# Feed-forward gates as seven quarter products, with the features' sums on VectorE

## The chip, the cores and the metric

The kernel runs on one core of a Trainium2 chip. The metric is the device time of one execution in microseconds; a profile by the hardware profiler lies beside it. Engines are TensorE (PE, weight loads PEld), VectorE (DVE), ScalarE (ACT), GpSimd (POOL) and SyncE (SP), which issues the loads of weights.

## The reference

A residual stream x of 512 tokens by 1024 features passes through four mixers (forgetting attention, retention, a sparse attention, a differential attention); the first two are each followed by a SwiGLU feed-forward network. All values are fp32. What matters here:

```
D_MODEL = 1024
SEQ = 512
D_FF = -(-8 * D_MODEL // (3 * 256)) * 256        # 2816

def swiglu(h, w_in, w_out):
    gu = h @ w_in
    return (jax.nn.silu(gu[..., :D_FF]) * gu[..., D_FF:]) @ w_out

for i in range(DEPTH):                           # 2
    ...
    h = rmsnorm(x, norm_ffn[i])
    x = x + swiglu(h, ffn_w_in[i], ffn_w_out[i])
```

## The kernel before

**Precision.** Each fp32 operand is kept as a high and a low part that TensorE takes at its fast fp32 setting; a product is three matmuls (high x high, high x low, low x high). Normalized features stand transposed in `HTh` and `HTl` (8 rows of 128 features, 512 tokens). Weights come from HBM as loads of 512 KB into four `raw` slots (SyncE, in the order of the list `LOADS`); a *split* makes `wh` (a ScalarE copy, `act_split`, L1751) and `wl = raw - wh` (VectorE, `dve_split`, L2488). A split piece of 1024 columns is a *chunk*; there are five `wh`/`wl` pairs, so that chunk n+5 can be split only when TensorE has used up chunk n, and every engine's program names its splits in that order, between its other work.

**The feed-forward network** (`pe_ffn`, `act_ffn`, `dve_ffn`, i = 0 and 1). The 2816 hidden features go in six groups, `FFG`: group 0 of 256, groups 1 to 5 of 512. TensorE's order is gate 0, up 0, then for g = 1 to 5: gate g, up g, down g-1, and last down 5. *Gate g* and *up g* are plain products (`pe_product`, L959): 4 chunks, in each 4 banks (128 hidden features each) x 2 rows of features x 3 matmuls of 128x128 weights against 512 tokens. Only gate 0 goes by halves of 256 tokens (`pe_by_half`, L1143). Banks of PSUM are taken in fours in turn (`banks4`). ScalarE takes the gate's banks through SiLU into `sg` (L1933), VectorE multiplies the up banks with them into `pr` (`take_up`, L2823), ScalarE casts that to `ah` (L1942), VectorE makes `al = pr - ah` (`rest`, L2831).

**Down 1 to 4** are done by Winograd's form of Strassen's scheme (`pe_seven`, L1052): seven products of quarters instead of eight, each quarter 256 rows of weights by 512 columns against 256 tokens. VectorE makes four sums of the activations (`sums`, L2837 to L2843) and four of the weights (`dve_sum`, L2538, in the order of `SEVEN`: T1, T2 and T3 right after the split of B11, T4 after that of B21), and takes 14 banks out as they end (`evict`, L2858 and L2866). The retention mixer's gates (`pe_unit`, L1092) are done in a variant, with the steps `UNIT_STEPS`: there a bank that has one product is copied by ScalarE into another bank (*seed*, L2113), and TensorE adds the next product onto the copy, so that the sums of products are mostly made in PSUM. Their sums of features are made by GpSimd.

Three engines wait on each other by counting semaphores; a table (`Tally`) resolves every wait to the count of the event that it names. A wait at the head of an engine holds all that is behind it.

```
UNIT = ("B11", "T1", "T2", "B21", "T3", "B22", "T4")
UNIT_STEPS = (("X", "A11"), ("Z", "S1"), ("Y", "S2"), ("X", "A12"), ("Y", "S3"), ("W", "S4"), ("Z", "A22"))
```

Of the kernel before, what the change touches and what calls it, by code (L numbers as in the profile page):

```python
# [14 lines left out]
S = 512  # L15
D = 1024
# [77 lines left out]
def weight_chunks():  # L94
# [22 lines left out]
    def seven(name, r0, rows, halves):  # L117
        first, n = len(loads), len(chunks)
        where = {q: first + k for k, q in enumerate(QUADS)}
        last = {q: n + SEVEN.index(HELD[q]) for q in QUADS}  # L120
        for q in QUADS:
            loads.append((name, r0 + rows * (int(q[1]) - 1), rows // 128, (halves[int(q[2]) - 1],), last[q], slot()))
        for form in SEVEN:
            chunks.append((rows // 128, halves[0][1], where, form, n))
# [6 lines left out]
    def ffn(i):  # L131
        def gate_up(g):
            c0, n = FFG[g]
            block8(f"ffi{i}", (c0, n))
            block8(f"ffi{i}", (FF + c0, n))
# [157 lines left out]
def memory(nc, ctx, I, C, out, scratch, kept):  # L293
# [50 lines left out]
    def ffn():  # L344
        f = Memory()
        f.ah, f.al = [sb(stack, "ah", [128, 4, S], F32R) for _ in range(2)], [sb(stack, "al", [128, 4, S], F32R) for _ in range(2)]
        f.sg, f.pr = sb(stack, "sg", [128, 4, S]), sb(stack, "pr", [128, 4, S])
        f.s = {form: [(sb(stack, "sh", [128, 2, 256], F32R), sb(stack, "sl", [128, 2, 256], F32R)) for _ in range(2)]
               for form in ("S1", "S2", "S4")}
        f.kept, f.form = [sb(stack, "kept", [128, 2, S]) for _ in range(2)], sb(stack, "form", [128, 1024])  # L350
        return f

    with ExitStack() as stack:
        M.ffn = [ffn()]
        M.norm["n2"] = norm_rows(stack)
        b = M.bias = Memory()
        b.tab, b.rv = sb(stack, "tab", [33, 16]), sb(stack, "rv", [16, 1024])
        b.oh = M.ffn[0].kept[1][0:33, :, :].rearrange("p r c -> p (r c)")
# [25 lines left out]
    with ExitStack() as stack:  # L384
# [4 lines left out]
        M.norm["n4"] = sb(stack, "gain", [128, D]), M.form, sb(stack, "cells", [128, 4, 8])  # L389
# [245 lines left out]
def pool_program(pool, T, M):  # L635
# [18 lines left out]
    pool_gain(pool, T, M, "fin", I["final_norm"], "ret")  # L654
    pool_gain(pool, T, M, "n4", I["norm_pre_2"][0], "ret")
# [82 lines left out]
def pool_forms(pool, T, M):  # L738
# [28 lines left out]
    step("S4", 2, s4, l(1, 0), ALU.add)  # L767

# [521 lines left out]
def pe_ffn(pe, T, M, i, late, closes):  # L1290
    at, up, f, ready, h_ = T.at, T.up, M.ffn[i], turned(late[0]), halves(M)

    def gate(g):
        n, a, b = FFG[g][1], f"gate{i}{g}", f"up{i}{g}"
        if g == 0:
            pe_by_half(pe, T, M, a, ready, dve_frees("act_silu", a), late)
        else:
            pe_product(pe, T, M, a, "F", 8, h_, ready, n, dve_frees("act_silu", a))
        pe_product(pe, T, M, b, "F", 8, h_, ready, n, dve_frees("dve_up", b))

    def down(g):
        def operand(k):
            return f.ah[g % 2][:, k, :], f.al[g % 2][:, k, :]
# [619 lines left out]
def act_ffn(act, T, M, i, late):  # L1923
    at, up, f = T.at, T.up, M.ffn[i]

    def take_gate(g):
        def take(o):
            if g < 2:
                stage_begins(act, T, ("fox", "ret")[i])
            if g and o < FFG[g - 1][1] // 128:  # L1930
                act.wait_ge(*at("dve_up", (f"up{i}{g - 1}", o)))
            act.wait_ge(*at("pe_product", (f"gate{i}{g}", o)))
            act.do.activation(f.sg[:, o, :], M.bank[T.bank[f"gate{i}{g}"][o]][:, :], ACT.Silu).then_inc(*up("act_silu", (f"gate{i}{g}", o)))  # L1933
        return take

    def take_up(g):
        def take(o):
            act.wait_ge(*at("dve_up", (f"up{i}{g}", o)))
            if g >= 2:
                act.wait_ge(*at("pe_product", down_end(i, g - 2)))  # L1940
            n = S // 2 if g in SEVENS and o < 2 else S
            act.do.activation(f.ah[g % 2][:, o, 0:n], f.pr[:, o, 0:n], ACT.Copy).then_inc(*up("act_ah", (i, g, o)))  # L1942
        return take

    def high(g, form):
        act.wait_ge(*at("dve_sum", (i, g, form)))
        act.do.activation(seven_form(f, g, form)[0], seven_sum(f, form), ACT.Copy).then_inc(*up("act_s", (i, g, form)))

# [7 lines left out]
    act_product(act, T, M, 2, 2, take_up(0))  # L1956
    for g in range(1, 6):
        take = take_gate(g)
        for c in range(4):
            if c == 3:  # L1960
                for o in range(4):
                    take(o)
# [4 lines left out]
        act_product(act, T, M, 4, 4, take_up(g))  # L1967
# [555 lines left out]
def dve_sum(dve, T, M, n, form):  # L2523
# [10 lines left out]
    if form == "T2" and dve.formed is not None:  # L2534
        dve.wait_ge(*T.at("dve_lo", dve.formed + SEVEN.index("T2")))
# [266 lines left out]
def dve_ffn(dve, T, M, i, late):  # L2802
# [7 lines left out]
    def take_up(g):  # L2810
        def take(o):
# [16 lines left out]
    def rest(g, o):  # L2828
        n = S // 2 if g in SEVENS and o < 2 else S
        dve.wait_ge(*at("act_ah", (i, g, o)))  # L2830
        dve.do.tensor_tensor(f.al[g % 2][:, o, 0:n], f.pr[:, o, 0:n], f.ah[g % 2][:, o, 0:n].bitcast(F32), ALU.subtract).then_inc(  # L2831
# [55 lines left out]

    for t in late[1]:
# [3 lines left out]
    dve_split(dve, T, M)  # L2892
    dve_split(dve, T, M)
    dve_product(dve, T, M, 2, 2, take_up(0))
    for g in range(1, 6):
        for c in range(4):
            dve_split(dve, T, M)
            if g - 1 in SEVENS:
                if c == 0:
                    for o in range(4):  # L2900
                        rest(g - 1, o)
                    sums(g - 1)
                else:
                    for form in (("S1", "S3"), ("S2", "S4"), ())[c - 1]:
                        low(g - 1, form)
        dve_product(dve, T, M, 4, 4, take_up(g))
# [10 lines left out]
    if i == 0:  # L2917
# [14 lines left out]
        dve_turn(dve, T, M, "n2", 0)  # L2932
        scale(1)
# [667 lines left out]
```

## Time and profile before

| | |
|---|---|
| median of 3 runs | 2005.05 us (2004.34 to 2005.12) |
| the profiled execution, its own time | 2004.02 us |
| its span | 2002.7 us |
| TensorE busy, matmuls | 1980.7 us (99%), 9877 |
| VectorE busy | 1189.3 us (59%), 2281 instructions |
| ScalarE busy | 824.1 us (41%), 1513 instructions |
| GpSimd busy | 337.1 us (17%), 436 instructions |
| mean of the DMA | 95 GB/s |

How to read it: a matmul's duration in the trace overlaps the next one's, since they are pipelined; the distance between two starts says what one costs. Engine shares are means over a span with many stages. The two networks run from about 249 to 603 us and from about 1001 to 1355 us of the span.

### The profile page before, as it was taken

The numbers are of one execution on the slowest core, as the hardware profiler recorded it, in microseconds if no ns is written. First come the engines' busy times: TensorE is split into PE (matmuls) and PEld (weight loads), VectorE is DVE, ScalarE is ACT, GpSimd is POOL, SyncE is SP. The second block draws the span as 40 slices with busy tenths as digits, with TensorE's granted clock in tenths as the row PEclk, the third lists the DMA queues.
The fourth block names the chain that finished last, engine by engine and source line by source line (L and its number), as shares of the span: only waits on it lengthen the run. The fifth ranks groups of instructions, "written<-read, shape, count | busy, mean of one in ns | idle before, by whom it ended". The sixth has DMA issues, their size and how long they took to land.

```text
span 2002.7 us, 26523 instructions
## 1 busy us (share of the span) xinstructions
PE 1980.7 (99%) x9877; PEld 1610.6 (80%) x9877; DVE 1189.3 (59%) x2281; ACT 824.1 (41%) x1513; POOL 337.1 (17%) x436
## 2 busy tenths in 40 slices
PE   9999999999999999999999999999999999999998
PEld 6888888888888886688888888888887888877776
DVE  5438445665674476777545665686536774635555
ACT  5226333333333224553333333344326784435462
POOL 1103110000001450000010000013003774212331
PEclk9999999999999999999999999999999999999999
DMA  5320143322335320243243322335421103423212
GB/s 175 106 95 22 55 134 97 98 85 84 116 95 189 95 85 32 79 142 116 64 137 102 98 86 83 116 95 175 129 90 56 34 23 116 119 83 100 73 50 84
DMA packets 98017, 190.99 MB, mean 95 GB/s; under 512 B 8504, under 2 KB 16736, under 8 KB 97762
## 3 DMA queue, kind: packets, MB, share of 16 engines
q1 hardware_dynamic: 90162, 163.31, 26.5%
q0 software_dynamic: 7456, 25.46, 3.9%
q8 instruction: 80, 1.31, 0.3%
q10 hardware_dynamic: 272, 0.52, 0.1%
q14 instruction: 47, 0.39, 0.1%
HBM read 182.91 MB, written 6.36 MB: 95 GB/s over the span
## 4 chain that ended last, share of the span: by engine, by line
PE 92%; DVE 4%; ACT 2%; issue 2%; DMA 1%; POOL 0%; SPq 0%; DVEq 0%; ACTq 0%; POOLq 0%
PE bank L959 49%; PE bank L1015 9%; PE bank L1052 8%; PE bank L1092 6%; PE bank L1623 4%; PE bank L1545 2%; PE bank L1522 2%; PE bank L1513 1%; PE bank L1379 1%; PE bank L1514 1%; PE bank L1143 1%; PE bank L1361 1%; PE bank L1637 1%; PE bank L1173 1%; PE bank L1660 1%
## 5 line engine op out<-in xcount | busy, mean ns | idle before, releaser
L2488 DVE TENSOR_TENSOR wl<-raw,wh 128x1024 fp32r<-128x1024 f32 x314 | 391.1, 1252 | 553.9 <-ACT wh L1751 552.9
L1751 ACT ACTIVATE wh<-raw 128x1024 fp32r<-128x1024 f32 x314 | 330.3, 1057 | 640.3 <-PE bank L959 511.2
L959 PE MATMUL bank<-hTh,wh 128*128 128x512 f32 x1184 | 460.9, 389 | 0.2 <-issue 0.2
L959 PE MATMUL bank<-hTl,wh 128*128 128x512 f32 x1184 | 460.7, 389 | 0.0
L959 PE MATMUL bank<-hTh,wl 128*128 128x512 f32 x1184 | 460.6, 389 | 0.0
L959 PEld LDWEIGHTS bank<-hTh,wh 128*128 128x128 f32 x1184 | 222.3, 188 | 46.8 <-issue 0.3
L959 PEld LDWEIGHTS bank<-hTh,wl 128*128 128x128 f32 x1184 | 222.3, 188 | 46.2
L959 PEld LDWEIGHTS bank<-hTl,wh 128*128 128x128 f32 x1184 | 222.3, 188 | 45.7
L611 POOL TENSOR_SCALAR cells<-cells 128x1 f32<-128x1 f32 x32 | 14.5, 452 | 721.7 <-ACT junk L1790 721.4
L1015 PE MATMUL bank<-wh,hTh 128*128 128x512 f32 x240 | 96.3, 401 | 3.0 <-DVE hTl L2606 1.4
L1015 PE MATMUL bank<-wh,hTl 128*128 128x512 f32 x240 | 94.4, 393 | 0.0
L1015 PE MATMUL bank<-wl,hTh 128*128 128x512 f32 x240 | 94.2, 392 | 0.0
L959 PE MATMUL bank<-wh,hTh 128*128 128x512 f32 x208 | 81.3, 391 | 0.0
L959 PE MATMUL bank<-wl,hTh 128*128 128x512 f32 x208 | 81.0, 389 | 0.0
L959 PE MATMUL bank<-wh,hTl 128*128 128x512 f32 x208 | 81.0, 389 | 0.0
L2627 DVE TENSOR_TENSOR x<-x,bank 128x512 f32<-128x512 f32 x72 | 48.1, 685 | 21.9 <-PE bank L1015 10.6
L1790 ACT ACTIVATE junk<-x 128x512 f32<-128x512 f32 x48 | 30.3, 632 | 68.9 <-DVE x L2627 61.6
L1015 PEld LDWEIGHTS bank<-wh,hTh 128*128 128x128 f32 x240 | 45.6, 190 | 14.0 <-issue 2.6
L1015 PEld LDWEIGHTS bank<-wh,hTl 128*128 128x128 f32 x240 | 45.5, 190 | 9.8
L1015 PEld LDWEIGHTS bank<-wl,hTh 128*128 128x128 f32 x240 | 45.7, 190 | 8.9
L1623 PE MATMUL bank<-hTh,wh 128*128 128x512 f32 x128 | 52.6, 411 | 0.0
L2866 DVE TENSOR_TENSOR x<-x,bank 128x512 f32<-128x512 f32 x80 | 51.1, 681 | 0.0
(472 smaller groups left out, 3800.6 us busy)
## 6 DMA issues: line engine op xcount, KB each, us to landing
raw<-in_ffn_w_in SPq DMA_DIRECT2D x88, 512.0 KB, 3.7
raw<-in_ffn_w_out SPq DMA_DIRECT2D x44, 512.0 KB, 3.7
raw<-in_ret_w_in SPq DMA_DIRECT2D x36, 512.0 KB, 3.9
raw<-in_diff_w_in SPq DMA_DIRECT2D x32, 512.0 KB, 3.8
raw<-in_fox_w_in SPq DMA_DIRECT2D x23, 512.0 KB, 3.8
raw<-in_nsa_w_in SPq DMA_DIRECT2D x20, 512.0 KB, 3.6
raw<-in_ret_w_out SPq DMA_DIRECT2D x16, 512.0 KB, 3.7
raw<-in_fox_w_out SPq DMA_DIRECT2D x8, 512.0 KB, 3.6
```

The lines of the kernel that those rows point to most:

```text
L959: i = pe.do.matmul(dst, x, y, start=first and k == 0 and q == 0, stop=stop)
L1015: i = pe.do.matmul(M.bank[bs[o]][:, :], x, y, start=cc == 0 and k == 0 and q == 0, stop=cc == each - 1 and end)
L1052: i = pe.do.matmul(M.bank[b][:, :], x, y, start=where not in seen and k == 0 and q == 0, stop=end, skip_group_check=True)
L1092: i = pe.do.matmul(M.bank[b][:, :], a, w[:, k, :], start=j < 2 and c == 0 and k == 0 and q == 0, stop=end, skip_group_check=True)
L1522: t = pe.do.transpose(M.bank[b][:, k * 128:k * 128 + 128], buf[:, k * 128:k * 128 + 128], M.ident[:, :])
L1545: m = pe.do.matmul(M.bank[b][64 * par:64 * par + 64, i * 128:i * 128 + 128], a.V[:, j, br * 256 + g * 64:br * 256 + g * 64 + 64], a.pT[(n ...
L1623: i = pe.do.matmul(M.bank[b][:, :], x, y, start=kk == 0 and q == 0, stop=c == 3 and end)
L1751: act.do.activation(M.hl[n % HL_SLOTS][0][:, 0:src.shape[1]], src, ACT.Copy).then_inc(*T.up("act_hi", n))
L1790: act.do.activation(junk[:, :], src, ACT.Square, scale=1 / 32, accum_out=cells[:, t, half:half + 1]).then_inc(*T.up("act_sum", (norm, t, h ...
L2488: dve.do.tensor_tensor(wl[:, 0:m], src, wh[:, 0:m].bitcast(F32), ALU.subtract).then_inc(*T.up("dve_lo", n))
L2627: dve.do.tensor_tensor(xs, xs, M.bank[T.bank[tag][o]][:, :], ALU.add).then_inc(*T.up("dve_x", (tag, o)))
L2866: dve.do.tensor_tensor(xs, xs, src, ALU.add).then_inc(*up("dve_seven", (tag, j, r)))
```

## The change

Gates of groups 2 to 5 in both networks become seven products of quarters, by `UNIT_STEPS` (`pe_gate`): a quarter is 512 rows of weights by 256 hidden features, against 256 tokens. A product is 2 banks' halves x 4 rows x 3 = 24 matmuls of 256 columns into one bank (its two halves of 256). Gate 1 stays plain. What goes with it:

- Weights of such a gate are loaded as four quarters and split as seven chunks in the order of `UNIT`; four subtractions on VectorE make T1 to T4 from them (`dve_sum`), in the `form` buffer and the slots.
- S1 to S4 of the features are made once a network, by VectorE, in groups 0 and 1: ten additions or subtractions (`feature_sums`, `late_sums`), four ScalarE casts and four VectorE subtractions (`feature`). They are kept in `xs`.
- In each such gate ScalarE makes three seeds (`seed`), keeps the fifth product in an SBUF tile (`keep`), and takes SiLU of four quarters (`silu`): two from PSUM, two from `sg`, after VectorE has added the kept product to a bank (`join`).
- `ah`, `al` and the sums' halves have one buffer where they had two (group 5 apart), so the casts of group g-1 move from the up stage of g-1 (ScalarE) and the first gate chunk of g (VectorE) into the gate stage of g. Sums of activations come at the end of that gate stage; the lows S1 and S3, S2 and S4 come with the first two up chunks.
- The gain of the norm n4 is loaded (GpSimd's queue) after gate 5 of network 1; `rv` lies in `xn`.

```diff
+            if g < 2:
+                block8(f"ffi{i}", (c0, n))
+            else:
+                seven(f"ffi{i}", 0, 512, ((c0, 256), (c0 + 256, 256)), UNIT)
             block8(f"ffi{i}", (FF + c0, n))
...
+    pool.wait_ge(*at("pe_product", ("gate15", 6)))
     pool_gain(pool, T, M, "n4", I["norm_pre_2"][0], "ret")
...
+def pe_gate(pe, T, M, i, tag, ready):
+    at, four = T.at, pe.banks4()
+    banks = T.bank[tag] = dict(zip("YWXZ", four))
+    T.bank[tag, "free"] = {where: list(pe.free[banks[where]]) for where in "YW"}
+    for j, (where, form) in enumerate(UNIT_STEPS):
+        n, b = pe.use, banks[where]
+        pe.use += 1
+        wh, wl, nk = chunk_views(M, n)
+        h, l = ffn_form(M, i, form)
+        if form[0] == "S":
+            pe.wait_ge(*at("act_xs", (i, form)))
+            pe.wait_ge(*at("dve_xs", (i, form)))
...
+        if j < 2:
+            pe_bank(pe, T, b)
+        else:
+            pe.wait_ge(*at("act_seed", (tag, {2: "Y", 3: "Y", 4: "W", 5: "W", 6: "Z"}[j])))
+        pe_weights(pe, T, n)
+        for r in range(2):
+            for k in range(nk):
+                x, y = wh[:, k, r * 128:r * 128 + 128], wl[:, k, r * 128:r * 128 + 128]
+                for q, (a, w) in enumerate([(x, h), (x, l), (y, h)]):
+                    m = pe.do.matmul(M.bank[b][:, r * 256:r * 256 + 256], a, w[:, k, :], start=j < 2 and r == 0 and k == 0 and q == 0,
+                                     stop=r == 1 and k == nk - 1 and q == 2, skip_group_check=True)
+        m.then_inc(*T.up("pe_product", (tag, j), ("chunk", n)))
...
+    def seed(g, to, of, j):
+        tag = f"gate{i}{g}"
+        bank = T.bank[tag]
+        act.wait_ge(*at("pe_product", (tag, j)))
...
+        act.do.activation(M.bank[bank[to]][:, :], M.bank[bank[of]][:, :], ACT.Copy).then_inc(*up("act_seed", (tag, to)))
...
-        act_product(act, T, M, 4, 4, take_up(g))
...
+    def join(g, q):
+        tag = f"gate{i}{g}"
+        dve.wait_ge(*at("pe_product", (tag, 4 if q == "C22" else 5)))
+        dve.wait_ge(*at("act_seed", (tag, "p5")))
+        src = M.bank[T.bank[tag]["Y" if q == "C22" else "W"]][:, :]
...
+        for j in range(7 if g > 1 else 0):
+            dve_split(dve, T, M)
+            if j < 4:
+                rest(g - 1, j)
+            if j == 4:
+                join(g, "C22")
+            if j == 5:
+                join(g, "C12")
+        if g > 1:
+            sums(g - 1)
```

**VectorE in the down stage of group 1** (network 0), the first five products. `kept` and `x` take the banks out, `wl` is a split, L2538 before and L2669 after are subtractions of weight quarters. Before:

```order
L2858 COPY kept_72<-bank1 128x512 [waits s_pe_product]
L2488 TENSOR_TENSOR wl_19<-raw_15,wh_18 128x1024 [waits s_act_hi]
L2866 TENSOR_TENSOR x_8<-x_8,bank2 128x512 [waits s_dve_x,s_pe_product]
L2866 TENSOR_TENSOR x_8<-x_8,bank3 128x512 [waits s_dve_x,s_pe_product]
L2488 TENSOR_TENSOR wl_21<-raw_16,wh_20 128x1024 [waits s_act_hi]
```

After:

```order
L2999 TENSOR_TENSOR x_8<-x_8,bank4 128x512 [waits s_dve_x,s_pe_product]
L2999 TENSOR_TENSOR x_8<-x_8,bank5 128x512 [waits s_dve_x,s_pe_product]
L2619 TENSOR_TENSOR wl_19<-raw_17,wh_18 128x1024 [waits s_act_hi]
L2669 TENSOR_TENSOR raw_17<-raw_14,raw_17 128x1024 [waits s_dve_lo,s_raw3,s_raw0]
L2669 TENSOR_TENSOR form_113<-raw_15,raw_17 128x1024 [waits s_dve_form,s_raw1]
L2669 TENSOR_TENSOR raw_14<-raw_15,raw_14 128x1024 [waits s_dve_form]
L2999 TENSOR_TENSOR x_8<-x_8,bank0 128x512 [waits s_dve_seven,s_pe_product]
L2999 TENSOR_TENSOR x_8<-x_8,bank1 128x512 [waits s_dve_seven,s_pe_product]
L2619 TENSOR_TENSOR wl_21<-raw_17,wh_20 128x1024 [waits s_act_hi]
```

Three subtractions for the next gate now stand between the evictions of the third and the fourth product of a down stage; before there was one split alone between two pairs of evictions all the way.

**ScalarE in the gate stage of group 2.** `wh` is a split; before, there were four splits, casts of sums and, at the end, four SiLUs of banks:

```order
L1751 ACTIVATE wh_24<-raw_15 128x1024 [waits s_pe_product,s_raw1]
L1947 ACTIVATE sh_66<-pr_59 128x512 [waits s_dve_sum]
L1947 ACTIVATE sh_70<-pr_59 128x512 [waits s_dve_sum]
L1751 ACTIVATE wh_26<-raw_16 128x1024 [waits s_pe_product,s_raw2]
L1933 ACTIVATE sg_58<-bank0 128x512 [waits s_pe_product]
L1933 ACTIVATE sg_58<-bank1 128x512 [waits s_pe_product]
```

After, from the second product on (L2009 casts, L2029 seeds, L2047 is SiLU):

```order
L1817 ACTIVATE wh_24<-raw_16 128x1024 [waits s_dve_form]
L2009 ACTIVATE ah_57<-pr_60 128x256 [waits s_dve_up]
L2029 ACTIVATE bank1<-bank0 128x512 [waits s_dve_x,s_pe_product]
L1817 ACTIVATE wh_26<-raw_17 128x1024 [waits s_raw3]
L2009 ACTIVATE ah_57<-pr_60 128x512 [waits s_dve_up]
L2047 ACTIVATE sg_59<-bank2 128x2x256 [waits s_pe_product]
L1817 ACTIVATE wh_18<-raw_14 128x1024 [waits s_raw0]
L2009 ACTIVATE ah_57<-pr_60 128x512 [waits s_dve_up]
L2029 ACTIVATE bank3<-bank0 128x512 [waits s_act_seed,s_pe_product]
L1817 ACTIVATE wh_20<-raw_15 128x1024 [waits s_raw1]
```

Each product now has a seed or a SiLU, a split and a cast behind it on ScalarE, in turn.

## Rows read from the trace of the kernel before

**Rows 1.** The page: busy us by engine; the granted clock in 40 slices
```profile
PE 1980.7 (99%) x9877; PEld 1610.6 (80%) x9877; DVE 1189.3 (59%) x2281; ACT 824.1 (41%) x1513; POOL 337.1 (17%) x436
...
PEclk9999999999999999999999999999999999999999
```
**Rows 2.** The page: chain that ended last, by engine
```profile
PE 92%; DVE 4%; ACT 2%; issue 2%; DMA 1%; POOL 0%; SPq 0%; DVEq 0%; ACTq 0%; POOLq 0%
```
**Rows 3.** Windows gate 3, up 3, down 2: length, PE, PEld, DVE, ACT, POOL, clock
```profile
392.62:414.39 21.77, 21.77 (x98) 18.01 (x97) 13.07 (x18) 8.24 (x11) 0.00 (x0) 1.00 0.39 122
414.39:436.16 21.77, 21.77 (x98) 18.04 (x97) 11.17 (x11) 5.37 (x7) 0.00 (x0) 1.00 0.10 29
436.16:455.43 19.27, 19.27 (x86) 15.82 (x85) 16.65 (x22) 8.77 (x10) 0.00 (x0) 1.00 0.56 161
```
**Rows 4.** Timeline of PE in gate 3, two starts 36 matmuls apart
```profile
409.72 0.39 PE L959 MATMUL bank<-hTh,wh 128*128 128x512 f32 x1
...
417.88 0.39 PE L959 MATMUL bank<-hTh,wh 128*128 128x512 f32 x1
```
**Rows 5.** Timeline of PE in gate 0, 256 columns, last two 57 apart
```profile
254.90 0.36 PE L1143 MATMUL bank<-hTh,wh 128*128 128x256 f32 x1
255.10 0.28 PE L1143 MATMUL bank<-hTl,wh 128*128 128x256 f32 x1
...
261.93 0.28 PE L1143 MATMUL bank<-hTl,wh 128*128 128x256 f32 x1
```
**Rows 6.** Line L1092, the retention gates: durations, and idle before them
```profile
L1092 PE MATMUL bank<-wh,hTh x96: 389/389/803, 737.2 to 905.8; 128*128 128x512 f32 x96
...
  issue: 0.7, 3
```
**Rows 7.** Line L1143: weight loads, ns min/median/max
```profile
L1143 PEld LDWEIGHTS bank<-hTh,wh x64: 188/192/192, 249.5 to 1014.2; 128*128 128x128 f32 x64
```
**Rows 8.** Timeline of DVE in down 2: start, us, idle before
```profile
448.58 1.23 DVE L2488 TENSOR_TENSOR wl<-raw,wh 128x1024 fp32r<-128x1024 f32 x1 [0.32 <-ACT wh L1751]
449.72 1.28 DVE L2861 TENSOR_TENSOR kept<-kept,bank 128x512 f32<-128x512 f32 x2
451.32 1.23 DVE L2488 TENSOR_TENSOR wl<-raw,wh 128x1024 fp32r<-128x1024 f32 x1 [0.33 <-ACT wh L1751]
```
**Rows 9.** Timeline of DVE in gate 3 and up 3: sums and splits
```profile
403.37 0.69 DVE L2839 TENSOR_TENSOR pr<-pr 128x512 f32<-128x512 f32 x1
...
416.25 1.23 DVE L2488 TENSOR_TENSOR wl<-raw,wh 128x1024 fp32r<-128x1024 f32 x1 [3.44 <-ACT wh L1751]
417.97 1.23 DVE L2538 TENSOR_TENSOR raw<-raw 128x1024 f32<-128x1024 f32 x1 [0.48 <-DVE wl L2488]
...
421.70 1.22 DVE L2488 TENSOR_TENSOR wl<-form,wh 128x1024 fp32r<-128x1024 f32 x1
...
432.15 1.23 DVE L2488 TENSOR_TENSOR wl<-raw,wh 128x1024 fp32r<-128x1024 f32 x1 [4.27 <-ACT wh L1751]
...
434.62 2.51 DVE L2823 TENSOR_TENSOR pr<-bank,sg 128x512 f32<-128x512 f32 x4
```
**Rows 10.** Timeline of ACT in down 2
```profile
450.23 1.06 ACT L1751 ACTIVATE wh<-raw 128x1024 fp32r<-128x1024 f32 x1 [1.68 <-PE bank L1052]
```
**Rows 11.** Line L2831, the lows of activations: ns min/median/max
```profile
L2831 DVE TENSOR_TENSOR al<-pr,ah x44: 418/684/693, 271.9 to 1331.4; 128x512 fp32r<-128x512 f32 x28, 128x256 fp32r<-128x256 f32 x16
```
**Rows 12.** Lines L2113 (seeds) and L1933 (SiLU): ns min/median/max
```profile
L2113 ACT ACTIVATE bank<-bank x18: 580/582/599, 742.3 to 894.0; 128x512 f32<-128x512 f32 x18
...
L1933 ACT ACTIVATE sg<-bank x44: 593/598/602, 262.3 to 1290.3; 128x512 f32<-128x512 f32 x44
```
**Rows 13.** Timeline of DVE in gate 1: a split, idle before it
```profile
285.31 1.23 DVE L2488 TENSOR_TENSOR wl<-raw,wh 128x1024 fp32r<-128x1024 f32 x1 [4.21 <-ACT wh L1751]
```
**Rows 14.** The page, DMA issues: KB each, us to landing
```profile
raw<-in_ffn_w_in SPq DMA_DIRECT2D x88, 512.0 KB, 3.7
```
**Rows 15.** Timeline of DVE in network 1, while POOL works
```profile
1021.54 2.12 DVE L2488 TENSOR_TENSOR wl<-raw,wh 128x1024 fp32r<-128x1024 f32 x1 [3.81 <-ACT wh L1751]
```

More of the change, by code:

```diff
@@ L115, in unit, with seven @@
                 chunks.append((2, 512, where[c], form, (n, c)))
-    def seven(name, r0, rows, halves):
+    def seven(name, r0, rows, halves, order=SEVEN):
         first, n = len(loads), len(chunks)
         where = {q: first + k for k, q in enumerate(QUADS)}
-        last = {q: n + SEVEN.index(HELD[q]) for q in QUADS}
+        last = {q: n + order.index(HELD[q]) for q in QUADS}
         for q in QUADS:
             loads.append((name, r0 + rows * (int(q[1]) - 1), rows // 128, (halves[int(q[2]) - 1],), last[q], slot()))
-        for form in SEVEN:
+        for form in order:
             chunks.append((rows // 128, halves[0][1], where, form, n))
@@ L388, in memory @@
         M.norm["fin"] = norm_rows(stack)
-        M.norm["n4"] = sb(stack, "gain", [128, D]), M.form, sb(stack, "cells", [128, 4, 8])
+        M.ffn[1].p5 = M.norm["fin"][1]
+        M.norm["n4"] = M.ffn[1].late_gain, M.form, sb(stack, "cells", [128, 4, 8])
     with ExitStack() as hold:
@@ L1955, in act_ffn @@
     act_split(act, T, M)
-    act_product(act, T, M, 2, 2, take_up(0))
-    for g in range(1, 6):
-        take = take_gate(g)
+    feature("S1")
+    act_split(act, T, M)
+    feature("S2")
+    for o in range(2):
+        take_up(0)(o)
+    act_split(act, T, M)
+    for g in range(1, 6):
+        if g == 1:
+            for c in range(4):
+                if c == 3:
+                    for o in range(4):
+                        take_gate(1)(o)
+                act_split(act, T, M)
+                if c in (1, 2):
+                    feature(("S3", "S4")[c - 1])
+        for j in range(7 if g > 1 else 0):
+            if j == 0:
+                seed(g, "Y", "X", 0)
+            if j == 1:
+                keep(g)
+            if j == 2:
+                seed(g, "W", "Y", 2)
+            if j == 3:
+                silu(g, "C11")
+            if j == 4:
+                seed(g, "Z", "Y", 4)
+            if j == 5:
+                silu(g, "C22")
+            if j == 6:
+                silu(g, "C12")
+            act_split(act, T, M)
+            if j < 4:
+                take_up(g - 1)(j)
+        if g > 1:
+            silu(g, "C21")
         for c in range(4):
-            if c == 3:
+            if c == 3 and g == 5:
                 for o in range(4):
-                    take(o)
+                    take_up(5)(o)
             act_split(act, T, M)
```

156 lines of the change are left out of this document (127 added, 29 removed).

## The prediction

> **What bounds the kernel now.** I read the page first. TensorE is busy 1980.7 of 2002.7 us and its granted clock stands at 9 tenths or more in every slice [rows 1]; the chain that ended last is 92% TensorE [rows 2]. So the question is how many microseconds of TensorE work the change removes, and whether a new wait gives them back. Next I read one round of the feed-forward network by stretches: gate 21.77, up 21.77, down 19.27 us, with TensorE busy through all of each, VectorE busy 13.07, 11.17 and 16.65, ScalarE 8.24, 5.37 and 8.77, the granted clock 1.00, which is the level of 2.4 GHz [rows 3]. Nothing ever makes TensorE wait there. The reader should see two things: every microsecond off the matmuls counts in full, and VectorE has its smallest margin in the down stage (16.65 of 19.27).
>
> **What TensorE loses and gains.** A busy time in the page overlaps the next, so the price of a matmul is the distance between starts. 512 columns: 36 steps from 409.72 to 417.88, 0.2267 us each [rows 4]. The first gate of each network already has 256 columns, in the form that the new product uses (weights stationary, features moving, hi/lo in threes): 57 steps from 255.10 to 261.93, 0.1198 us each [rows 5]. The half-wide matmul thus costs 53% of the wide one, not 50%.
> - Removed, per gate of groups 2 to 5: 4 chunks x 4 banks x 2 rows x 3 = 96 matmuls x 0.2267 = 21.77 us (the gate stretch has just this length [rows 3]).
> - Added: 7 products x 2 x 4 x 3 = 168 matmuls x 0.1198 = 20.13 us.
> - Gain 1.64 us a gate, x 8 gates (4 groups, 2 networks) = 13.1 us. At plainly seven eighths of the work the gain would be 21.77/8 = 2.72 a gate, 21.8 in all; the price of the narrow matmul eats 8.7 of that.
>
> The six borders between products inside a gate have semaphore waits. The retention gates in the kernel before are built the same way (seeded banks, waits at each product) and cost TensorE 0.7 us of issue time in all three units together [rows 6]; the lower bound is 0. The upper bound is the first step after transposes, 0.20 instead of 0.12 [rows 5]: 7 x 0.08 x 8 = 4.5 us. I take 0, the nearer kin, and keep 4.5 for the range.
>
> The Trainium skill (TensorE: Matmul & The Clock Gate, The mechanism) says that a weight load overlaps matmuls in flight only where their row groups differ; here all rows are used. That speaks against a change that adds 576 loads. The trace disagrees: loads of 188 to 192 ns [rows 7] stand under starts 120 ns apart [rows 5], so they do overlap; unhidden, the 72 more loads would cost 13.5 us a gate. The same page (Back-to-back issue gap) gives N/2.4 + 2.5 ns, that is 109 and 216 ns: by it the gate would go from 20.7 to 18.3 us and the kernel would gain 19 us. The rows read 120 and 227, and the measurement decides.
>
> **What the others get, and what hides it.** VectorE, per gate: 3 more splits, 4 subtractions of weight quarters, 2 joins. A split holds it 1.14 us (448.58 to 449.72), a pair of evictions 1.27 with its wait, 1.20 without [rows 8]. First split with its three subtractions: 416.25 to 421.70 = 5.45 us; split with the fourth: 432.15 to 434.62 = 2.47 [rows 9]. In busy time 3 x 1.23 + 4 x 1.23 + 2 x 0.68 = 10 us a round: 40.9 becomes 50.9 of 61.2. Enough on average, so order decides. The weights are split five chunks ahead, so the gate's first quarter and its three subtractions come in the down stage before it, which then holds 16.65 + 4.9 = 21.6 us of work in 19.27.
>
> I walk VectorE through that stage, zero at TensorE's start, product j ending at 2.75(j+1), ScalarE's half of a split done 1.3 us later (the split of 451.32 starts 1.09 after ScalarE's at 450.23 [rows 8, 10]). j=0 and 1: as before, done at 7.97. j=2: evictions to 9.2, split with subtractions 9.58 to 15.03 (product 3 has ended at 11.0: now VectorE is late). j=3: to 17.35. j=4: first eviction done 17.95, second 18.55, split 19.7. j=5: split with the fourth subtraction to 23.4. j=6: 25.7. The next gate's first product goes into the bank that the first eviction of j=4 frees: 17.95 against 19.27, **1.3 us to spare**. That is the tightest place. Its second bank is free at 18.55 against 22.1; its fifth chunk is split at 25.7 against 30.8. Inside the down stage banks are reused three products later (eviction of product 2 done at 9.2, wanted at 13.7).
>
> Gate stage, 2.87 us a product: VectorE has one split (1.14) and one cast (0.42 or 0.68 [rows 11]) or join a product, about 1.8 of 2.87, so the lateness with which it enters is gone by the fifth product. ScalarE has 7 splits x 1.06 + 3 seeds x 0.58 + 1 kept copy + 4 SiLU x 0.6 + 4 casts = some 14 of 20.1 us [rows 10, 12]. A seed waits for its product and is wanted when the next has ended: 2.87 - 0.25 - 0.58 = about 2.0 us to spare, if ScalarE isn't held by a split of a form; the last form that it needs then (T4) is there at 23.4, before the gate's second product ends at 25.0. At the end of this stage VectorE has three more subtractions with their split and the four sums of activations: it starts on them some 3 us after TensorE's last product and needs 5.45 + 4 x 0.7 [rows 9] = 8.3 us; the down stage wants the results 21.8 us after that product. In the up stage VectorE idles 4.2 us of each 5.44 where it has only splits [rows 13].
>
> Feature sums: 10 additions and 4 lows of 1024 columns, about 14 x 1.3 = 18 us a network, in the plain groups 0 and 1, where VectorE waits 4.2 us in 5.4 [rows 13] and the first use is 55 us off. Cost nothing; without that cover 18 x 2 = 36 us. Loads: same bytes, four slots. The third quarter's load can start when its slot's split is done at 5.2, lands 3.7 us later [rows 14], wanted at 12.3. Hidden. The norm gain that now comes late lands in an up stage; while GpSimd works, VectorE's split took 2.12 instead of 1.23 [rows 15]: once 0.9 us, hidden. Removed waits: none that TensorE had.
>
> **Sum.** The profiled execution took 2004.02 us (span 2002.7): 2004.0 - 13.1 = 1990.9. The median of the runs is 1.0 above the profiled one: **1992 us**.
>
> **Rivals.**
> - *Borders and seeds cost something* (chance 0.14). For: every product now waits for ScalarE within 2.9 us, where the retention unit had 5.4. Against: [rows 6]. 0.1 us on 6 borders x 8 up to 1 us a gate: 5 to 8 us back, 1997 to 2000.
> - *VectorE becomes the bound* (0.05, the slower side). Place: the eviction of product 4 of a down stage, 6 times (groups 3 to 5). For: 21.6 us of work in 19.27. Against: 1.3 us to spare by my walk. If the 5.3 us of subtractions all showed but the 1.3, 6 x 4.0 = 24 us: 2004 - 13 + 24 = 2015. It decides from 13.1 / 6 = 2.2 us of lateness a stage, that is when VectorE is 3.5 us later than I walk it.
> - *The narrow matmul isn't worth it* (0.07, within 0.2%). At 21.77/168 = 0.1296 us the gain is nothing; the three S-forms read new buffers that no row shows. For: 0.2 instead of 0.12 after a switch. Against: 57 steps in a row at 0.1198. 2002 to 2005.
> - *The loads show after all* (0.01, slower). 72 x 8 more loads of 0.188 in the open: 2004 + 108 - 13 = 2099; the mechanism is that a load waits for the matmul before it. Against: the starts of [rows 5]. The page's rule on row groups would have it so.
> - *More gain* (0.03). The new product has 24 matmuls in one bank without a change of operand width, so its step might fall to half of 0.2267: 168 x 0.1133 = 19.04, 2.73 x 8 = 21.8, 1983. For: nothing in the rows but the wide step itself. The page's gap formula would give something near it.
>
> **How the numbers follow.** Forecast 0.70, its own range 1990.5 to 1996.5 (the border bound above). Above 1999 lie a third of the first rival (0.04), the two slower ones (0.06) and the one without gain (0.07), below 1990 the last (0.03): 1990 to 1999 leaves out 2 in 10. A measurement of this kernel can tell about 0.2% (4 us) from none: faster 0.70 + 0.03 + 0.14 = 0.87; same 0.07; slower 0.06.
>
> **What would show it.** Right: matmuls of 256 columns up from 192 to 1536, 0.120 us apart; gate stretches 20.1 to 20.3 us; VectorE busy near 1300 us, ScalarE near 877; no wait of TensorE in the networks. Wrong: TensorE idle before the new product's line with the eviction, the seed or a split as releaser, or steps over 0.125 us there. The prediction falls if the down stage before a gate ends with VectorE over 1.3 us further behind than walked.

## The result, and the profile after

The changed kernel takes 1987.82 us (median of 4 runs, 1986.49 to 1988.15) against 2004.95 (4 runs on the same chip, 2004.34 to 2005.12): ratio 0.9914, 95% interval 0.9897 to 0.9931. On a second chip it was 1987.22 against 2003.94 (0.9916, 0.9901 to 0.9930). So it gained 17 us where 13.1 were forecast, and the time lies below the forecast range. The profiled execution took 1988.07 us (span 1986.8), 15.95 us below the profiled one of before.

The page of the changed kernel, busy us by engine and the granted clock in 40 slices, to be read beside [rows 1]:

```profile
PE 1962.7 (99%) x10453; PEld 1623.7 (82%) x10453; DVE 1295.8 (65%) x2381; ACT 870.6 (44%) x1577; POOL 338.2 (17%) x436
...
PEclk8999999999999999999999999999999999999999
```

VectorE and ScalarE have the work that was forecast (near 1300 and 877 us), and TensorE is as full as it was. Windows of gate 3, up 3 and down 2 in network 0 (length, PE, PEld, DVE, ACT, POOL, clock), the same stretches as in [rows 3]:

```profile
390.47:409.97 19.50, 19.50 (x170) 19.50 (x169) 15.19 (x19) 12.03 (x17) 0.00 (x0) 1.00 0.50 174
409.97:431.75 21.78, 21.78 (x98) 18.03 (x97) 17.73 (x21) 7.58 (x10) 0.00 (x0) 1.00 0.18 60
431.75:450.98 19.23, 19.23 (x85) 15.78 (x84) 17.52 (x21) 7.45 (x7) 0.00 (x0) 1.00 0.32 91
```

The up and down stages are as long as before and have no wait. The gate is 19.50 us: 21.77 before, 20.13 forecast. All eight gates are alike, as the windows that hold one each show (the first, the last and the row with their sum):

```profile
328.78:348.27 19.49, 19.49 (x169) 19.49 (x168) 11.03 (x14) 12.03 (x17) 0.00 (x0) 1.00 0.48 152
...
1252.93:1272.44 19.51, 19.51 (x169) 19.50 (x168) 14.84 (x19) 12.03 (x17) 0.00 (x0) 1.00 0.51 171
sum 156.06, PE 156.06 PEld 156.04 DVE 111.46 ACT 96.25 POOL 0.00; mean PE 19.51 PEld 19.50 DVE 13.93 ACT 12.03 POOL 0.00
```

8 x 21.77 - 156.06 = 18.1 us on the gates by these windows; matched matmul by matmul against the trace of before, the first matmul behind network 1 starts 17.7 us earlier (1336.33 for 1353.98), so 0.4 us are lost between the gates. The stretch behind the networks, from that matmul to the last one, took 644.05 us in this execution and 642.33 in the one of before, so 1.7 us are lost there again. The forecast error is thus inside the gate, and 0.62 us a gate in size. Where in the gate, the timeline of TensorE in gate 3 says (start, duration; the first two rows lie in the product of the plain quarter A11, the last two in those of the sums S1 and S2):

```profile
391.53 0.28 PE L1174 MATMUL bank<-hTh,wh 128*128 128x256 f32 x1
...
392.97 0.28 PE L1174 MATMUL bank<-hTh,wh 128*128 128x256 f32 x1
...
393.91 0.28 PE L1174 MATMUL bank<-xs,wl 128*128 128x256 f32 x1
...
396.97 0.28 PE L1174 MATMUL bank<-xs,wl 128*128 128x256 f32 x1
```

Twelve steps on `hTh` and `hTl` take 1.44 us, 0.120 each: the price of [rows 5]. Twenty-seven steps on `xs` take 3.06 us, 0.1133 each: half of the wide step of [rows 4]. The view of line L1174 has the same in durations (ns, min/median/max; the loads of the weights differ too):

```profile
L1174 PE MATMUL bank<-xs,wh x512: 276/276/286, 331.6 to 1269.4; 128*128 128x256 f32 x171
L1174 PEld LDWEIGHTS bank<-hTh,wh x192: 188/192/192, 328.5 to 1272.0; 128*128 128x128 f32 x192
L1174 PE MATMUL bank<-hTh,wh x192: 277/283/283, 328.8 to 1272.1; 128*128 128x256 f32 x192
```

By starts, the products of a gate take 2.87, 2.74, 2.72, 2.86, 2.74, 2.72 and 2.86 us in the order of `UNIT_STEPS` (A11, S1, S2, A12, S3, S4, A22), which makes 19.51. The question for the experiments is why a matmul of one shape, in one loop, has two prices.

VectorE in down 2, the tight place of the prediction (stage begun at 431.75; rows of [rows 8] before):

```profile
441.35 1.23 DVE L2619 TENSOR_TENSOR wl<-raw,wh 128x1024 fp32r<-128x1024 f32 x1 [0.33 <-ACT wh L1817]
442.71 1.23 DVE L2669 TENSOR_TENSOR raw<-raw 128x1024 f32<-128x1024 f32 x1
444.04 1.23 DVE L2669 TENSOR_TENSOR form<-raw 128x1024 f32<-128x1024 f32 x1
445.30 1.23 DVE L2669 TENSOR_TENSOR raw<-raw 128x1024 f32<-128x1024 f32 x1
446.44 1.28 DVE L2999 TENSOR_TENSOR x<-x,bank 128x512 f32<-128x512 f32 x2
...
448.77 1.28 DVE L2994 TENSOR_TENSOR kept<-kept,bank 128x512 f32<-128x512 f32 x2
449.96 1.22 DVE L2619 TENSOR_TENSOR wl<-form,wh 128x1024 fp32r<-128x1024 f32 x1
```

The row at 448.77 is the pair of evictions of product 4. The first of the pair is done 0.68 after its start, at 449.45, 17.7 us into the stage; TensorE wants that bank at 450.98 and has it 1.5 us early.

### The profile page after: what moved, and what is told of

The parts are those of the page before. It is cut to its first block, busy times and chain, and to the rows that moved or that the text cites. A ratio compares the mean times of both kernels' runs of the same rounds, so it can differ in the third digit from the quotient of the medians.

```text
span 1986.8 us, 27909 instructions
## 1 busy us (share of the span) xinstructions
PE 1962.7 (99%) x10453; PEld 1623.7 (82%) x10453; DVE 1295.8 (65%) x2381; ACT 870.6 (44%) x1577; POOL 338.2 (17%) x436
## 4 chain that ended last, share of the span: by engine, by line
PE 92%; DVE 4%; ACT 2%; issue 2%; DMA 1%; POOL 0%; SPq 0%; DVEq 0%; ACTq 0%; POOLq 0%
PE bank L987 40%; PE bank L1043 9%; PE bank L1174 8%; PE bank L1080 8%; PE bank L1120 6%; PE bank L1689 4%; PE bank L1611 2%; PE bank L1588 2%; PE bank L1579 1%; PE bank L1445 1%; PE bank L1580 1%; PE bank L1207 1%; PE bank L1427 1%; PE bank L1703 1%; PE bank L1237 1%
## 5 line engine op out<-in xcount | busy, mean ns | idle before, releaser
L987 PE MATMUL bank<-hTh,wh 128*128 128x512 f32 x928 | 361.5, 390 | 0.2 <-issue 0.2
L987 PE MATMUL bank<-hTl,wh 128*128 128x512 f32 x928 | 361.2, 389 | 0.0
L987 PE MATMUL bank<-hTh,wl 128*128 128x512 f32 x928 | 361.0, 389 | 0.0
L987 PEld LDWEIGHTS bank<-hTh,wl 128*128 128x128 f32 x928 | 174.2, 188 | 36.3
L987 PEld LDWEIGHTS bank<-hTl,wh 128*128 128x128 f32 x928 | 174.2, 188 | 35.6
L1174 PE MATMUL bank<-xs,wh 128*128 128x256 f32 x512 | 88.1, 277 | 0.0
L1174 PEld LDWEIGHTS bank<-xs,wh 128*128 128x128 f32 x512 | 77.3, 188 | 0.0
L1174 PE MATMUL bank<-xs,wl 128*128 128x256 f32 x256 | 70.7, 276 | 0.0
L2758 DVE TENSOR_TENSOR x<-x,bank 128x512 f32<-128x512 f32 x72 | 48.2, 685 | 21.8 <-PE bank L1043 10.5
L1174 PE MATMUL bank<-hTh,wl 128*128 128x256 f32 x192 | 54.2, 283 | 0.0
```

Source lines behind the costliest of these rows:

```text
L987: i = pe.do.matmul(dst, x, y, start=first and k == 0 and q == 0, stop=stop)
L1174: m = pe.do.matmul(M.bank[b][:, r * 256:r * 256 + 256], a, w[:, k, :], start=j < 2 and r == 0 and k == 0 and q == 0, stop=r == 1 and k == ...
L2758: dve.do.tensor_tensor(xs, xs, M.bank[T.bank[tag][o]][:, :], ALU.add).then_inc(*T.up("dve_x", (tag, o)))
```

## The experiments

Six variants of the changed kernel and two measuring kernels ran, and three kernels once more; times are single runs unless a median is given.

### The buffer that the matmul reads

Two kernels change only which operands the seven products read, so the values of their gates are not the reference's:

```diff
 e_all_quarters
-        h, l = ffn_form(M, i, form)
+        h, l = ffn_form(M, i, {"S1": "A11", "S2": "A12", "S3": "A22", "S4": "A11"}.get(form, form))
 e_all_xs
-        h, l = ffn_form(M, i, form)
+        h, l = ffn_form(M, i, {"A11": "S1", "A12": "S2", "A22": "S4"}.get(form, form))
+        for x in ("S1", "S2", "S3", "S4"):
+            pe.wait_ge(*at("act_xs", (i, x)))
+            pe.wait_ge(*at("dve_xs", (i, x)))
```

> The changed kernel with the products S1 to S4 of the new gates reading quarters of hTh and hTl in place of xs (so these gates' values are not the reference's). If the moving operand's buffer sets the step, every product takes 2.87 us as A12 does now: a gate 7 x 2.87 = 20.1 us in place of 19.51, the kernel 8 x 0.56 = 4.5 us longer than the changed one, which is the time that was forecast. If the step hangs on the weights (sums against plain quarters) or on the place of the product in the gate, gates stay at 19.5 us.

> The changed kernel with the products A11, A12 and A22 of the new gates reading xs too (these gates' values are not the reference's). By the buffer theory every product takes 2.72 us: a gate 19.05 us, the kernel 8 x 0.46 = 3.7 us shorter than the changed one. By the theory of weights or of place gates stay at 19.5 us.

Measured: 1992.10 us with quarters alone, 1987.05 with `xs` alone. Windows of one gate with quarters alone, and of the gates of groups 3 and 4 with `xs` alone:

```profile
391.24:411.38 20.14, 20.14 (x169) 20.13 (x168) 15.37 (x19) 12.01 (x17) 0.00 (x0) 1.00 0.55 171
```

```profile
389.42:408.47 19.05, 19.05 (x169) 19.05 (x168) 15.04 (x19) 12.02 (x17) 0.00 (x0) 1.00 0.54 174
449.48:469.26 19.78, 19.78 (x169) 19.78 (x168) 14.91 (x19) 12.02 (x17) 0.00 (x0) 1.00 0.48 164
```

With quarters alone all eight gates take 20.14 to 20.15: it is the buffer, not the weights and not the place of the product in the gate, and the forecast of 20.13 was right for that buffer. The other direction held in part: two gates of eight (groups 2 and 3 of network 0) fell to the expected 19.05 us, six took 19.79 (0.1178 a step), so together the gates gained nothing over the changed kernel's. There is a second pace at the same operands.

### One matmul by itself

> A measuring kernel: it computes nothing of the reference, only rows of 96 fp32r matmuls of 256 columns (two rows of 512) on constant data, in the order of the new gate's products (high, low, high), each row with another place or spacing of the moving operand or of the weights. It is to say why, in the changed kernel, products on S1 to S4 (buffer xs) step 0.1135 us and products on quarters of hTh and hTl 0.120. Theory spacing (what the two operands' distance or the rows' distance makes): the row of hTh/hTl quarters steps 0.120, xs 0.1135, and the fast value moves with the distance (rows 1 KB apart, or low part 4 KB from high), at whichever place. Theory place (where the buffer begins, to 64, 128 or 256 bytes): the 0.120 goes away 64 bytes on, and xs becomes slow 64 bytes on. Theory traffic (nothing of the operands, but what other engines do with those buffers or with the weights at the time): all rows step alike here, 0.1133 to 0.1135.

The measuring kernel has one loop for each case, all with the same body. `H`, `X` and `W` are the bytes at which `hTh`, `xs` and the first `wh` begin in a partition in the changed kernel:

```python
H, X, W = 32896, 131904, 90752
...
        for k, (a, b) in enumerate(steps(H, H + 16384, 2048)):         # high, low, bytes from row to row
            i = nc.tensor.matmul(bank[0][:, 0:256], a, b, start=k == 0, stop=k == 95, skip_group_check=True)
```

Its groups by line (busy us, mean ns of one). L40 is `hTh`'s place, L43 `xs`'s, L64 the spacing of `hTh` at `xs`'s place, L67 the spacing of `xs` at `hTh`'s place, L55 `xs` 64 bytes on, L85 `hTh`'s place with the weights 64 bytes on, L94 and L97 512 columns at `hTh`'s and at `xs`'s place:

```profile
L97 PE MATMUL bank<-m 128*128 128x512 f32 x96 | 22.6, 394 | 0.0
L94 PE MATMUL bank<-m 128*128 128x512 f32 x96 | 21.9, 389 | 0.0
...
L55 PE MATMUL bank<-m 128*128 128x256 f32 x96 | 11.7, 283 | 0.0
...
L40 PE MATMUL bank<-m 128*128 128x256 f32 x96 | 11.7, 283 | 0.0
...
L67 PE MATMUL bank<-m 128*128 128x256 f32 x96 | 11.7, 283 | 0.0
...
L43 PE MATMUL bank<-m 128*128 128x256 f32 x96 | 11.1, 276 | 0.0
...
L85 PE MATMUL bank<-m 128*128 128x256 f32 x96 | 11.0, 276 | 0.0
...
L64 PE MATMUL bank<-m 128*128 128x256 f32 x96 | 11.0, 276 | 0.0
```

The reader is to see 283 against 276; by starts the settled steps are 120.0 ns against 113.3. The spacing does nothing: L64 and L43 agree, L67 and L40 agree. The traffic theory falls, since no other engine works here. Place it is, but neither buffer's place alone: 64 bytes more on `xs` makes it slow, and 64 bytes more on the *weights* makes `hTh` fast. What counts is where the moving operand begins against where the weights begin. `hTh` and the weights both stand at 128 modulo 256, a difference of 0; `xs` stands at 64, a difference of 192 (and -64 with the weights moved is 192 as well). With 512 columns it is the other way round: 0 is the fast case (L94), 192 the slow one (L97).

The second measuring kernel sweeps the difference.

> A second measuring kernel, again on constant data and without the reference's work: rows of 96 matmuls of 256 columns (and 48 of 512) whose moving operand begins 0, 16, ... 240 bytes on from where it stands at the same place of a 256-byte block as the weights; a short lead of the plain case ahead of each row. The first measuring kernel gave, by (moving - weights) mod 256: 0 120.0 ns, 32 116.7, 64 117.8, 128 118.6, 192 113.3, and with 512 columns 0 226.7, 192 233.3. Theory of difference: only this difference counts, so both 96 bytes on gives the same as neither, and the rows repeat those five values; the wide matmul is best at 0. Theory of absolute place: both 96 bytes on gives another step. Theory of history (the step also hangs on what ran before, since three engines of the load and the read fall into step in one way or another): the row at 192 takes 113.3 behind 256-column leads at 0 and about 117.8 behind some wide lead, as the all-xs kernel had 113.3 in two gates and 117.8 in six.

Steps as mean distances between starts in the settled second half of each row, to 0.1 ns, from the trace of that kernel (`hTh`'s place plus so many bytes, the lead at difference 0). Over whole rows the means differ from these by up to 0.6 ns, since the first steps behind a lead differ:

```
bytes, 256 columns      0     16    32    48    64    80    96    112   128   144   160   176   192   208   224   240
ns a step               120.0 118.6 117.8 118.3 117.8 120.0 119.9 113.3 118.6 118.7 117.3 119.3 113.3 119.1 118.3 117.2
bytes, 512 columns      0     32    64    96    128   160   192   224
ns a step               226.7 233.3 228.9 233.1 233.5 234.3 233.3 233.3
```

Some of its groups by line: L136 and L145 have both operands 96 bytes on, at differences 0 and 192 (48 matmuls); L199 is `xs`'s place behind a lead of 512 columns at difference 0, L211 the same behind such a lead at 192:

```profile
L199 PE MATMUL bank<-m 128*128 128x256 f32 x96 | 11.5, 281 | 0.0
...
L211 PE MATMUL bank<-m 128*128 128x256 f32 x96 | 11.1, 276 | 0.0
...
L136 PE MATMUL bank<-m 128*128 128x256 f32 x48 | 5.9, 282 | 0.0
L145 PE MATMUL bank<-m 128*128 128x256 f32 x48 | 5.6, 277 | 0.0
```

The theory of difference holds: moving both by 96 bytes leaves 120.0 and 113.3 as they were. So does the theory of history, with a correction: the same loop at difference 192 steps 113.3 ns behind a wide lead at 192, or a 256-column lead at 0 or 64, and 117.8 behind a wide lead at 0 or 64 or a 256-column lead at 128, for all of its 96 matmuls. The gates on `xs` alone show the same two paces. In both traces of the changed kernel A11 (difference 0, a mean step of 120) stands ahead of S1, and every S product falls into the pace of 113.3. That order is not enough by itself, though: a gate of the run with one more VectorE instruction, below, had A11 ahead of it and took 117.8 all the same in S1 and S2. The sweep also corrected me: at 32 bytes the first kernel had 116.7 and the second 117.8, behind rows at a difference of 64 and of 0. What inside TensorE or the memory makes the difference count, and what holds a pace, isn't shown by any of these runs; that stays open.

### Sixty-four bytes in the kernel itself

```diff
 e_xs64
+        sb(stack, "pad", [128, 16])
         xs = sb(stack, "xs", [128, 6, 1024], F32R)
...
+        sb(stack, "pad", [128, 48])
         f.ah, f.al = ([x[:, :, :], xs[:, k:k + 2, :].rearrange("p j (i s) -> p (j i) s", i=2)]
 e_ah64
+        sb(stack, "pad", [128, 16])
         f.ah, f.al = ([x[:, :, :], xs[:, k:k + 2, :].rearrange("p j (i s) -> p (j i) s", i=2)]
```

The pad of 16 values is the 64 bytes; the second pad of `e_xs64` makes up 256 bytes, so that `ah` and what follows stay where they were within a block of 256.

> The changed kernel with xs moved 64 bytes on in memory, nothing else. Theory of difference: xs then stands to the weights as hTh does, S products step 0.120, a gate takes 20.15 in place of 19.51 us, the kernel 8 x 0.64 = 5.1 us more than the changed one, 1992.9: the forecast time. If the buffer's layout (contiguous rows) or its own data made the fast step, nothing changes: 1987.8. Group 5's ah and al lie in xs too and may gain 0.1 to 0.2 us a down stage.

Measured: 1992.65 us (median of 4, 1990.85 to 1993.50), ratio to before 0.9939 (0.9922 to 0.9955). Windows of gate 3 and down 2 of this kernel:

```profile
391.17:411.31 20.14, 20.14 (x169) 20.13 (x168) 15.38 (x19) 12.01 (x17) 0.00 (x0) 1.00 0.51 176
...
433.09:452.32 19.23, 19.23 (x85) 15.78 (x84) 17.52 (x21) 7.43 (x7) 0.00 (x0) 1.00 0.30 93
```

This is the experiment that carries the verdict. The same instructions on the same values, `xs` 64 bytes further on, and gate and kernel are where they were forecast, 20.14 us and 1992.65. The intervals of the two ratios to before still overlap a little, so the traces must say it: all eight gates take 20.14 to 20.15 us here and 19.50 to 19.51 there, and the first matmul behind network 1 starts at 1341.14 for 1336.33. The changed kernel's 4.8 us over that are owed to where the allocator put a buffer.

> The changed kernel with ah, al, the sums' halves and what follows moved 64 bytes on, xs where it is. These are the stationary operands of the down stages, whose 512-column matmuls step 0.2265 to 0.232 us now, against 0.2267 with hTh. Theory of difference: down 1 to 4 fall from 19.23 to 84 x 0.2267 = 19.04 us, plain down 0 a little too, some 1.5 to 2 us for the kernel, 1986. If the place does nothing to wide matmuls: 1987.8.

> The changed kernel with ah, al and what follows 64 bytes on, again, beside the changed kernel. Theory of difference: down 1 to 4 are 0.19 us shorter each, gates stay at 19.51, the plain down stages gain a little, so 1.5 to 2.3 us below the changed kernel of this chip. If the 1985.6 of the first time was the chip or the run: no difference.

> The changed kernel once more, for the pair with the next run on one chip. 1987.8 us again, ratio to before 0.9914. In its trace the stretch behind the networks (matmuls of the sparse and the differential attention), which took 644.05 us in the changed kernel's trace and 642.33 in the one of before: between 643 and 645 if the change lengthened it, anywhere from 642 to 645 if short waits and half-rate steps there differ from run to run.

Measured for `e_ah64`: 1985.55 us (median of 4, 1985.09 to 1986.47), and once more on the second chip (`r_ah64`) 1985.16 (4 runs, 1984.82 to 1986.54) beside 1987.22 of the changed kernel (`r_after`, 1986.09 to 1987.89). The window of down 2 in `r_ah64`:

```profile
431.75:450.79 19.04, 19.04 (x85) 15.77 (x84) 17.41 (x21) 7.43 (x7) 0.00 (x0) 1.00 0.30 90
```

19.04 for 19.23: 84 wide matmuls at 0.2267 in place of 0.2289, where the stationary `ah` had stood at a difference of 64 (228.9 in the table above). Eight such stages make 1.5 of the 2.1 us. This version has the lowest median of all versions of the kernel here, 19 us below before (0.9907, 0.9891 to 0.9924, on the second chip); its interval overlaps that of the changed kernel.

### How near VectorE is to being the bound

```diff
+                if j == 4 and g < 5:
+                    for k in range(3):                      # e_more1: range(1)
+                        x = M.xn[0][:, :]
+                        dve.do.tensor_tensor(x, x, x, ALU.max).then_inc(*up("dve_more", (i, g, k)))
+                        dve.wait_ge(*at("dve_more", (i, g, k)))
                 for r in range(2):
                     evict(g - 1, j, r)
```

> The changed kernel with three more VectorE instructions of 1.2 us ahead of the eviction of product 4 in the down stages of groups 1 to 3 (6 stages). The trace of the changed kernel has that eviction's first bank done at 449.45 where TensorE begins the next gate at 450.98, 1.5 us to spare. Slack theory: 3.7 - 1.5 = 2.2 us of waiting in front of gates 3, 4 and 5 in both networks, 13 us longer than the changed kernel, with TensorE idle in front of the first matmul of a gate, released by VectorE. If VectorE is far from the path: no difference. If it is on it already in more places than this one: up to 6 x 3.7 = 22 us.

> The changed kernel with one more VectorE instruction of 1.2 us ahead of the eviction of product 4 in the down stages of groups 1 to 3. Slack theory (1.5 us to spare at this place, by which three more made TensorE wait 2.1 to 2.5 us in front of each of the six gates): hidden, no wait of TensorE in front of a gate, within 1 us of the changed kernel but for the clock at its start. If the margin is smaller: up to 1.2 us six times and, as in the run with three, half-rate steps behind the wait.

Measured: 2007.72 us with three more, 1987.16 with one. With one TensorE has no wait in front of a gate that the trace names, as expected; one gate began 0.14 us late. One gate of the eight took 19.73 us, and only its first two S products were slower:

```profile
1130.96:1150.69 19.73, 19.73 (x169) 19.73 (x168) 16.02 (x20) 12.02 (x17) 0.00 (x0) 1.00 0.50 165
```

S1 and S2 stepped 0.1178 there, the second pace of above, S3 and S4 0.1133. With three, the waits of TensorE in the networks (us in total, times, longest):

```profile
PE bank L1174 <- DVE kept L2994: 8.6, 4, 2.1
PE bank L1174 <- DVE kept L2991: 4.6, 2, 2.5
```

13.2 us in six waits in front of L1174, released by the eviction of product 4, where the slack theory had 13. But the kernel was 20 us longer. The windows behind one of these waits (PEclk is the figure behind the counts of POOL), and TensorE's timeline there:

```profile
453.00:456.00 3.00, 0.86 (x7) 0.80 (x7) 2.93 (x5) 1.06 (x1) 0.00 (x0) 1.00 0.23 89
456.00:458.00 2.00, 2.00 (x13) 2.00 (x12) 2.00 (x4) 0.00 (x0) 0.00 (x0) 0.61 0.00 0
```

```profile
455.20 0.39 PE L1174 MATMUL bank<-hTh,wh 128*128 128x256 f32 x1 [2.14 <-DVE kept L2994]
...
456.26 0.28 PE L1174 MATMUL bank<-hTh,wl 128*128 128x256 f32 x1
456.38 0.35 PE L1174 MATMUL bank<-hTh,wh 128*128 128x256 f32 x1
456.52 0.42 PE L1174 MATMUL bank<-hTl,wh 128*128 128x256 f32 x1
456.74 0.42 PE L1174 MATMUL bank<-hTh,wl 128*128 128x256 f32 x1
```

The engine sat idle for 2.14 us and went on at 0.12 us a step; 1.2 us later the granted clock fell and the steps were 0.21, the level of 1.2 GHz, for some 16 matmuls. Four of the six gates lost 1.6 us that way, 6.4 us more; the clock fell 0.3, 0.7, 1.2 and 1.2 us after the work went on. The other two gates, one behind the longest wait of 2.49 us, kept the full clock and lost 0.1 us each. By starts a wait of 2.14 us puts its gate back by 2.30 (2.53 from the last matmul ahead of it, where 0.23 is usual), so a stall of 2.1 us cost 3.9 where the clock fell, and the six waits 14.2 us.

### The stretch behind the networks

> The kernel before, once more, for its trace: the stretch behind the networks took 642.33 us there. If it is as long as in the changed kernel's traces (643.2 to 644.6) now, the change has no part in that; if it stays near 642.3, the change costs about 1 us there.

The kernel before ran once more (2004.37 us) and took 642.50 us there in that second trace (642.33 in the first), the changed kernel 642.74 in its second (644.05 in the first), its six variants 643.1 to 644.6. Windows of the changed kernel's first trace and then of the kernel before over the same ten microseconds of the sparse attention, twice:

```profile
1502.40:1512.40 10.00, 7.96 (x37) 6.39 (x35) 5.33 (x31) 6.87 (x18) 1.99 (x4) 0.86 0.31 106
1512.40:1522.40 10.00, 9.95 (x77) 8.57 (x77) 8.05 (x39) 8.05 (x28) 7.09 (x14) 0.80 0.01 2
```

```profile
1520.00:1530.00 10.00, 7.78 (x38) 6.00 (x37) 5.53 (x31) 7.28 (x18) 2.13 (x5) 0.97 0.33 107
1530.00:1540.00 10.00, 9.95 (x84) 8.45 (x83) 8.23 (x39) 8.47 (x30) 7.44 (x14) 0.86 0.00 0
```

TensorE waits 2 us there in both kernels, and how long it runs at the lower clock behind that differs. One kernel's two traces differ by 1.3 us in this stretch: over the 20 us shown the clock was 0.83 in the first trace of the changed kernel and 1.00 in its second. Where it was 0.91, the stretch took 642.33 and 642.50 us in the two traces of before and 643.14, 643.15 and 643.19 in `e_all_quarters`, `e_all_xs` and `r_ah64`: 0.7 us more at one clock. Matched matmul by matmul, these 0.7 us are lost in two places of the sparse attention, 0.35 at each. This matmul is the second, which starts 0.23 us behind the one ahead of it before and 0.58 us after the change:

```profile
1645.29 0.37 PE L1513 MATMUL bank<-kcs,hTl 128*128 128x288 f32 x1
```

```profile
1629.24 0.37 PE L1579 MATMUL bank<-kcs,hTl 128*128 128x288 f32 x1 [0.29 <-DVE scs L3525]
```

Both traces of the changed kernel and all of its variants' have both losses, but for `e_more1` and `e_more3`, which differ from it only in VectorE's added instructions; neither trace of before has them. So about 1.0 of the 1.7 us is the clock's and 0.7 came with the change, though not with the gates' own work. Why VectorE is late there isn't shown.

## Why the prediction was wrong in size

The step that failed is the added term, "168 matmuls x 0.1198 = 20.13 us". Its mechanism was right (every microsecond off the matmuls counts in full, half-wide matmuls cost more than half, no new wait in the networks), but the price came from one buffer. 72 of the 168 matmuls read that buffer and cost 0.119 to 0.120 us; the 96 on `xs` cost 0.1137. That is 19.51 us a gate, a gain of 2.26 and not 1.64, 8 x 0.62 = 5.0 us in all. Against 13.1, the networks gave 17.7; 0.7 of these went again behind the networks, where the prediction had put nothing.

Point by point:

- *What bounds the kernel.* Right. TensorE has no wait in either network, and the 17.7 us show in the time but for the 0.7 us behind them and what the clock varies there.
- *Removed, 21.77 a gate.* Right, and up and down stages kept their lengths.
- *Added, 20.13.* Wrong by 0.62, as said. The prediction had named the weak spot, "the three S-forms read new buffers that no row shows" (four forms, in fact), and used it only on the side of a loss. The number for the other side stood in its last rival, half the wide step, with a chance of 0.03.
- *The rival of more gain.* Its gate of 19.04 us was a little nearer to the measured 19.51 than the forecast's 20.13, its time of 1983 a little further off than 1992, and its step of 0.1133 is that of the `xs` products; its mechanism ("24 matmuls in one bank without a change of operand width") is refuted: with quarters alone the products have all of that and step 0.120. An estimate by the formula that the Trainium skill (TensorE: Matmul & The Clock Gate, Back-to-back issue gap) gives for the gap of a matmul taken by itself, N / 2.4 + 2.5 ns, makes the gate 18.3 us. The trace disagrees: it is 19.5, and even the quickest pace, 0.1133, is above the 0.109 of that formula.
- *Borders, 0 taken, 4.5 at most.* Right with 0. The step over a border is 0.113 or 0.120, like the steps ahead of it, and the one behind it 0.113 to 0.121.
- *Seeds, 2.0 us to spare.* Right. In gate 3 the copy that the fifth product needs ran from 398.99 to 399.57, and that product began near 401.65.
- *VectorE's walk through the down stage.* Right within 0.4 us: the split with its three subtractions from 9.60 to 14.7 us (walked 9.58 to 15.03), the critical eviction done at 17.7 (17.95), 1.5 us to spare (1.3). One more instruction of 1.2 us fitted in, three more made TensorE wait. The walk priced the wait itself about right (13 us expected, 13.2 of idle time), but neither the prediction's rival nor the expectation had the half-rate steps behind it.
- *Feature sums, loads, the late gain.* Hidden, as forecast: no wait of TensorE in a network goes to any of them.
- *The loads show after all, the narrow matmul isn't worth it.* Neither came.

The range ended at 1990 because only the price of the wide matmul halved lay below, and that was given 3 in 100. A buffer that isn't in any row should have had a bound on each side: 0.1133 for all 96 matmuls gives 8 x 96 x 0.0065 = 5.0 us, and a lower end of 1987. That the allocator put `xs` at a fast place was luck for the kernel: 64 bytes on, the forecast would have been met.

## What to carry to other kernels

- A price read from a trace belongs to its operands' places too. Before multiplying it by new instructions, look at where the new buffer begins against the other operand, modulo 256 bytes; if it differs from the one priced, let the range take in both prices.
- When TensorE is the bound, a pad of 64 bytes is an edit worth timing: it moved this kernel by 4.8 us one way and by 2.1 the other.
- A margin found by walking an engine through a stage can be tested by adding one, then three, idle instructions ahead of the critical one. Price a wait in front of TensorE at more than its length: here four waits of 2.1 us cost 3.9 each, a fifth 2.4.

## What of the hardware I had not expected

A matmul of 256 columns with its weight load steps from 113.3 to 120.0 ns, by the difference between the moving operand's start and the weights' start modulo 256 bytes (fast at 112 and 192, slow at 0, 80 and 96), and by nothing else of the places that were tried; one of 512 columns is best at 0 (226.7), takes 228.9 at 64 and 233 to 234 at the six other multiples of 32. At a difference of 192 there are two lasting paces, 113.3 and 117.8; in the measuring kernel the row ahead chose between them, in the gates that alone does not decide it. And a stall of 2.1 us was followed in four cases of five, 0.3 to 1.2 us after work went on, by some 16 matmuls at the level of 1.2 GHz, which cost 1.6 us more.
